# The next pair's gather between down products and scatter, and feature transposes moved behind the down products, in a mixture-of-experts layer

**Profiler page.** The page is one execution under the profiler, slowest core; times in us unless marked ns, Lnnn a source line. Parts: engine busy times, 40 slices in busy tenths (PEclk is TensorE's granted clock), DMA queues, the critical chain, the costliest instruction groups (busy, mean ns, idle before and its releaser), DMA issues.

```text
span 1168.2 us, 13591 instructions
## 1 busy us (share of the span) xinstructions
PE 1099.5 (94%) x5490; PEld 526.4 (45%) x5490; DVE 336.3 (29%) x773; ACT 206.3 (18%) x361; POOL 14.2 (1%) x27
## 2 busy tenths in 40 slices
PE   8999999999999999989899998898989898989997
PEld 6878888553443434333434343334333433343433
DVE  2256442132232222313122223131313131313223
ACT  2438781031001000101000001010101010101012
POOL 3010000000000000000000000000000000000000
PEclk9999999999999999999989999999999999999999
DMA  9814237859999999999999999999999999999993
GB/s 317 268 37 126 92 109 305 343 211 422 421 433 429 432 432 432 431 432 434 433 431 429 429 431 431 433 432 431 432 431 432 432 433 431 431 431 430 427 427 127
DMA packets 39734, 433.66 MB, mean 371 GB/s; under 512 B 3144, under 2 KB 19682, under 8 KB 23188
## 3 DMA queue, kind: packets, MB, share of 16 engines
q1 hardware_dynamic: 38144, 429.45, 87.7%
q0 software_dynamic: 960, 2.30, 0.6%
q10 hardware_dynamic: 596, 1.45, 0.4%
HBM read 432.13 MB, written 1.05 MB: 371 GB/s over the span
## 4 chain that ended last, share of the span: by engine, by line
PE 72%; DMA 23%; DVE 2%; ACT 1%; issue 1%; SPq 0%; POOL 0%; ACTq 0%; DVEq 0%; POOLq 0%
PE psum L1717 27%; PE psum L1733 14%; DMA arena<-in_w_down 13%; DMA ring<-in_w_down 7%; PE psum L1616 5%; PE psum L1566 4%; PE psum L1758 4%; PE psum L1366 2%; PE psum L1545 2%; DMA arena<-in_w_gate_up 2%; PE psum L1585 2%; PE psum L1689 2%; PE psum L1815 1%; PE psum L1326 1%; ACT kst L785 1%
## 5 line engine op out<-in xcount | busy, mean ns | idle before, releaser
L1717 PE MATMUL psum<-arena 128*64 128x512 f32 x1016 | 225.6, 597 | 4.5 <-DMA arena<-in_w_gate_up 4.4
L1717 PE MATMUL psum<-ring,arena 128*64 128x512 f32 x968 | 216.5, 600 | 6.7 <-DMA ring<-in_w_gate_up 6.7
L1209 DVE TENSOR_TENSOR h<-h,psum 128x1024 f32<-128x1024 f32 x64 | 75.2, 1217 | 418.7 <-PE psum L1758 418.7
L1717 PEld LDWEIGHTS psum<-arena 128*64 128x64 f32 x1016 | 70.4, 137 | 142.2 <-issue 134.3
L1717 PEld LDWEIGHTS psum<-ring,arena 128*64 128x64 f32 x968 | 67.5, 138 | 138.3 <-issue 134.3
L1733 PE MATMUL psum<-ring,arena 128*64 128x512 f32 x544 | 120.5, 595 | 9.8 <-DMA ring<-in_w_down 7.4
L1733 PE MATMUL psum<-arena 128*64 128x512 f32 x480 | 107.8, 602 | 9.2 <-DMA arena<-in_w_down 8.8
L1189 DVE TENSOR_TENSOR arena<-psum,biasT 128x512 f32<-128x512 f32 x64 | 43.9, 686 | 196.6 <-PE psum L1689 196.6
L775 ACT ACTIVATE arena<-arena 128x512 f32<-128x512 f32 x32 | 20.2, 630 | 413.6 <-DVE arena L1193 413.6
L1758 PE MATMUL psum<-kst,wr 64*128 64x512 f32 x256 | 63.6, 611 | 25.1 <-ACT kst L785 25.1
L1733 PEld LDWEIGHTS psum<-ring,arena 128*64 128x64 f32 x544 | 40.6, 137 | 78.0 <-issue 78.0
(11 more groups left out here) (232 smaller groups left out, 765.3 us busy)
## 6 DMA issues: line engine op xcount, KB each, us to landing
arena<-in_w_gate_up SPq DMA_DIRECT2D x28, 4096.0 KB, 27.7
ring<-in_w_gate_up SPq DMA_DIRECT2D x27, 4096.0 KB, 30.2
arena<-in_w_down SPq DMA_DIRECT2D x14, 4096.0 KB, 29.3
ring<-in_w_down SPq DMA_DIRECT2D x12, 4096.0 KB, 29.3
ring<-in_w_in SPq DMA_DIRECT2D x14, 1024.0 KB, 12.2
arena<-in_w_gate_up SPq DMA_DIRECT2D x13, 1024.0 KB, 13.9
arena<-in_w_gate_up SPq DMA_DIRECT2D x5, 2048.0 KB, 23.6
ring<-in_w_down SPq DMA_DIRECT2D x10, 1024.0 KB, 15.4
```

Of the source, the lines that this page charges most:

```text
L1209: v.tensor_tensor(half, half, banks(4 + 2 * t, 6 + 2 * t), ALU.add).then_inc(s_acc[t], 1)
L1717: ins = mm(bank[home + n][h * CAP:(h + 1) * CAP, :], xg[:, c, e * CAP:(e + 1) * CAP], w[:, h * D + n * 512:h * D + (n + 1) * 512], start=c ...
```

**Old kernel.**

| | us |
|---|---|
| median of 3 runs | 1170.92 |
| lowest, highest | 1168.32, 1171.08 |
| profiled execution | 1169.95 |
| span of its profile | 1168.2 |
| TensorE busy | 1099.5 (94%) |
| VectorE busy | 336.3 (29%) |
| ScalarE busy | 206.3 (18%) |
| chain that ended last: TensorE | 72% |
| chain that ended last: DMA | 23% |

**Task.**

```python
def expert_block(args):
    tok, e, g = args
    xb = h_pad[tok]
    gu = xb @ w_gate_up[e] + b_gate_up[e]
    x_glu, x_lin = gu[:, :D_EXPERT], gu[:, D_EXPERT:]
    x_glu = jnp.minimum(x_glu, SWIGLU_LIMIT)
    x_lin = jnp.clip(x_lin, -SWIGLU_LIMIT, SWIGLU_LIMIT)
    act = x_glu * jax.nn.sigmoid(SWIGLU_ALPHA * x_glu) * (x_lin + 1)
    yb = act @ w_down[e] + b_down[e]
    return yb * g[:, None].astype(yb.dtype)
```

**Modification.** TensorE gathers the next pair between the first expert's down product and its scatter; the second bank of the gather waits for ScalarE's copy of the down rows out of bank 1. The transposes of the next pair's first expert go between the down product and the scatter of the pair's second expert, into banks 2 and 3, and no longer into the middle of the next gate-up product; the first pair's stand ahead of the loop. A new semaphore tells TensorE when VectorE has read banks 2 and 3, and the gate-up product that writes them next waits for it. VectorE and ScalarE follow the same order: VectorE clamps the next pair's first expert before it adds the second's rows, and scales the gathered tokens before it adds the first's. Both feature halves are now read from PSUM before the first is clamped. The last pair's transposes of its first expert have gone from its gate-up product as well.

```diff
--- before.py
+++ after.py
@@ -355,7 +355,8 @@
         s_pgf = sem("gated_pick_transposed")
         s_pgt = sem("gated_pick_in_sbuf")
         s_glu = sem("glu_clamped")
-        s_lin = sem("linear_part_out_of_psum")
+        s_lin = sem("features_of_odd_expert_out_of_psum")
+        s_low = sem("features_of_even_expert_out_of_psum")
         s_sig = sem("sigmoid_ready")
         s_act = sem("activation_ready")
         s_y = sem("down_rows_in_sbuf")
@@ -787,7 +788,6 @@
             def expert_pair(tb, u, last):
                 a = tb * (2 * UNROLL) + 2 * u
                 o = 2 * EXPERT_LOADS * u
-                sigmoid(a)
                 rows_out(tb, o + 1, 2)
                 pick_out(a, 7)
                 if last:
@@ -798,6 +798,8 @@
                     rows_out(tb, o + 4, 2)
                 pick_out(a + 1, 0 if last else 7)
                 down_out(tb, o + 3 if last else o + 5)
+                if not last:
+                    sigmoid(a + 2)
 
             with sc.Fori(0, n_pass) as b:
                 rows_out(sc.snap(b * TURNS), -1, 6)
@@ -805,6 +807,7 @@
                 sc.activation(biasT[:].rearrange("p (h n) -> p h n", h=2),
                               banks(0, 2).rearrange("p (h n) -> p h n", h=2)[:, :, 0:CH * EXPERTS],
                               ACT.Copy).then_inc(s_bT, 1)
+                sigmoid(b * EXPERTS)
                 with sc.Fori(0, BIAS_TURN) as j:
                     tb = sc.snap(b * TURNS + j)
                     for u in range(UNROLL):
@@ -1141,9 +1144,9 @@
             n_pass = dve.value_load(npi[0:1, 0:1], min_val=1, max_val=SEQ // CAP)
             bias = biasT[:].rearrange("p (m e) -> p m e", e=EXPERTS)
 
-            STEPS, GATE_STEPS = 3, 4
+            STEPS, FIRST_STEPS = 3, 4 + 4
             TURN_STEPS = 2 * UNROLL * STEPS
-            PASS_STEPS = GATE_STEPS + EXPERTS * STEPS + 1
+            PASS_STEPS = FIRST_STEPS + (EXPERTS - 1) * STEPS + 1
 
             def gate_weights(mlink, b):
 
@@ -1181,18 +1184,22 @@
                 pick_pair(cols(pair + 2, 2)).then_inc(s_pick, 1)
                 dve.wait_ge(s_pick, g + 1)
 
-            def clamped(mlink, x, e):
-
-                rows = banks(4, 6).rearrange("p (m j) -> p m j", m=8)
+            def clamped(mlink, x, e, home, read=None, count=None):
+
+                rows = banks(home, home + 2).rearrange("p (m j) -> p m j", m=8)
 
                 def with_bias(dst, src, m):
                     return v.tensor_tensor(dst.rearrange("p (m j) -> p m j", m=8), src,
                                            bias[:, m:m + 8, cols(e, 1)].broadcast_to([P, 8, CAP]), ALU.add)
                 dve.wait_ge(s_tf, x + 1)
                 mlink(with_bias(glu, rows[:, :, 0:CAP], 0))
+                if read is None:
+                    mlink(with_bias(lin, rows[:, :, CAP:2 * CAP], 8))
+                else:
+                    with_bias(lin, rows[:, :, CAP:2 * CAP], 8).then_inc(read, 1)
                 v.tensor_scalar(glu, glu, 7.0, None, ALU.min).then_inc(s_glu, 1)
-                with_bias(lin, rows[:, :, CAP:2 * CAP], 8).then_inc(s_lin, 1)
-                dve.wait_ge(s_lin, x + 1)
+                if read is not None:
+                    dve.wait_ge(read, count)
                 mlink(v.tensor_scalar(lin, lin, 7.0, -7.0, ALU.min, ALU.max))
 
             def activated(mlink, x):
@@ -1216,26 +1223,32 @@
                 x = tb * (2 * UNROLL) + 2 * u
                 pair = j * (2 * UNROLL) + 2 * u
                 picks(mlink, g, pair)
-                clamped(mlink, x, pair)
-                activated(mlink, x)
                 if last:
-                    clamped(mlink, x + 1, pair + 1)
+                    clamped(mlink, x + 1, pair + 1, 4, s_lin, g + 1)
                     slot_done(dve, tb, 2 * EXPERT_LOADS * u + 2)
                     activated(mlink, x + 1)
+                    add_rows(x)
+                    add_rows(x + 1)
+                    return
+                gathered(g + 1)
                 add_rows(x)
-                if not last:
-                    gathered(g + 1)
-                    clamped(mlink, x + 1, pair + 1)
-                    activated(mlink, x + 1)
+                clamped(mlink, x + 1, pair + 1, 4, s_lin, g + 1)
+                activated(mlink, x + 1)
+                clamped(mlink, x + 2, pair + 2, 2, s_low, g + 2)
                 add_rows(x + 1)
+                activated(mlink, x + 2)
 
             with dve.Fori(0, n_pass) as b:
                 gathered(b * PAIRS)
                 mlink = expert_steps(dve.snap(b * PASS_STEPS))
+                v.memset(st[:, 51:52], 0.0).then_inc(s_low, 1)
                 gate_weights(mlink, b)
+                x = b * EXPERTS
+                clamped(mlink, x, 0, 4)
+                activated(mlink, x)
                 with dve.Fori(0, BIAS_TURN) as j:
                     tb = dve.snap(b * TURNS + j)
-                    mlink = expert_steps(dve.snap(b * PASS_STEPS + j * TURN_STEPS + GATE_STEPS))
+                    mlink = expert_steps(dve.snap(b * PASS_STEPS + j * TURN_STEPS + FIRST_STEPS))
                     for u in range(UNROLL):
                         expert_pair(mlink, tb, u, j, False)
                 for t in range(2):
@@ -1682,11 +1695,11 @@
             for n in range(2, ROT):
                 wait_emptied(pe, last_jobs[n])
 
-            def features(x):
+            def features(x, home):
 
                 pe.wait_ge(s_gl, x + 1)
                 for m in range(CH):
-                    ins = tr(bank[4 + m // 4][:, (m % 4) * P:(m % 4 + 1) * P], gl[:, m * P:(m + 1) * P], ident)
+                    ins = tr(bank[home + m // 4][:, (m % 4) * P:(m % 4 + 1) * P], gl[:, m * P:(m + 1) * P], ident)
                 ins.then_inc(s_tf, 1)
 
             def arrived(tb, o):
@@ -1766,28 +1779,27 @@
                 x = tb * (2 * UNROLL) + 2 * u
                 o = 2 * EXPERT_LOADS * u
 
-                def first_features():
-
-                    pe.wait_ge(s_pkg, g + 1)
-                    features(x)
-
-                def second_features():
+                def odd_features():
 
                     pe.wait_ge(s_acc[0], x + 1)
-                    features(x + 1)
-
-                gate_up(tb, o, 1, 2, None, first_features, ending)
+                    features(x + 1, 4)
+
+                pe.wait_ge(s_low, g + 1)
+                gate_up(tb, o, 1, 2, None, None, ending)
+                pe.wait_ge(s_pkg, g + 1)
                 pick_rows(x, 0)
                 down(tb, o + 2, x)
-                scatter(x)
                 pe.wait_ge(s_pick, g + 1)
                 gather(0)
+                pe.wait_ge(s_y, x + 1)
                 gather(1)
-                gate_up(tb, o + 3, 0, 2, g * 2 + 2, second_features)
+                scatter(x)
+                gate_up(tb, o + 3, 0, 2, g * 2 + 2, odd_features)
                 for t in range(2):
                     pe.wait_ge(s_acc[t], x + 1)
                 pick_rows(x + 1, 1)
                 down(tb, o + 5, x + 1, half_loaded[ESLOT] if ending else None)
+                features(x + 2, 2)
                 scatter(x + 1)
 
             def end_quarter(idx, q, b):
@@ -1816,12 +1829,10 @@
                                      eslot(idx)[:, (2 * j + h) * D + n * 512:(2 * j + h) * D + (n + 1) * 512],
                                      start=c == 0, stop=c == CH - 1)
                     used(ins, idx)
-                    if c == 3:
-                        pe.wait_ge(s_pkg, g + 1)
-                        features(x)
+                pe.wait_ge(s_pkg, g + 1)
                 pick_rows(x, 0)
+                features(x + 1, 4)
                 pe.wait_ge(s_act, x + 1)
-                features(x + 1)
                 idx = first + 2
                 for c in range(CH):
                     if c % 2 == 0:
@@ -1829,7 +1840,7 @@
                     ins = down_chunk(c, eslot(idx)[:, c * D:(c + 1) * D], c == 0, c == CH - 1)
                     if c % 2 == 1:
                         used(ins, idx)
-                pe.wait_ge(s_lin, x + 2)
+                pe.wait_ge(s_lin, g + 1)
                 scatter(x)
                 pick_rows(x + 1, 1, 0)
                 pe.wait_ge(s_act, x + 2)
@@ -1854,6 +1865,7 @@
                 gate_up(pe.snap(b * TURNS), -GU_LOADS, 0, 6, x, None)
                 pe.wait_ge(s_bias, 32)
                 bias_features()
+                features(x, 4)
                 parts[0] = fine
                 with pe.Fori(0, BIAS_TURN) as j:
                     tb = pe.snap(b * TURNS + j)
```

**Forecast.** The weight stream was taken to bound most of the expert stage, with TensorE setting the end behind the last load wait. 1170.9 - 2.3 = 1168.6 us, 8 times in 10 between 1166.8 and 1171.2.

**Effect.** The kernel needs nearly the same time, 0.35% less.

| | before | after |
|---|---|---|
| median, us | 1170.92 (1168.32 to 1172.91, 5 runs) | 1166.30 (1165.67 to 1167.38, 5 runs) |
| profiled execution, us | 1169.95 | 1166.38 |
| span of its profile, us | 1168.2 | 1164.6 |

The ratio is 0.9965, with a 95% interval of 0.9953 to 0.9978: 2.6 to 5.5 us less, 4.1 us in the middle. A gain of more than 0.3%, as the ratio shows it, had been given a chance of 0.26.

What follows compares the result with a forecast made beforehand.

Steps and rivals of the forecast that it cites:

- The mechanism: Over most of the expert stage the weight stream bounds; TensorE savings ahead of its last load wait are handed back.
- the three changed places: Scatters at 1065.57, 1090.79 and 1119.77 us, behind the last load wait, each to save 0.78 us.
- The rival explanation: From the experiments: TensorE's shorter path through all 32 experts frees slots sooner, speeding the stream; no chance given.
- The term that was too small: Saving at three scatters behind the last load wait: 3 x 0.78 = 2.3 us.
- The way to slower: VectorE reads banks 2 and 3 late, gate-up products stand still 3 us each: about 1174.5 us; slower had 0.06.

**Why the prediction was right, and one term too small.**

**The mechanism held.** The prediction said that the weight stream sets the time up to the down product of the 28th of 32 experts, that what TensorE saves before it is handed back, and that only the three changed places behind it count. The cause of the measured gain is that: behind the last wait for a weight load TensorE sets the end, and there three waits of 0.78 us for ScalarE's copy of the down rows are filled with work that had to be done anyway, and two gate-up products are no longer cut by transposes. From the start of the 28th expert's down product to the start of the last one the kernel took 91.4 us before and 88.6 us after. With the new order only behind that product the stretch was 88.6 us; with the new order everywhere except there it was 91.4 us, and the kernel took 1.0002 (0.9994 to 1.0011) of the time before.

**What was handed back.** Between 620 and 1020 us TensorE's waits for ScalarE ahead of the scatter fell from 11.0 us to nothing, and its waits for weight loads rose from 20.0 to 29.7 us, with the DMA share at 1.00 and 432 GB/s in both kernels. The Trainium skill, in "DMA: Bandwidth & Descriptors", section "Where 436 GB/s comes from", puts the ceiling of the 16 ports into SBUF at 435.2 GB/s. The trace agrees: at 432 GB/s the stretch has less than 1% left to gain. The rival explanation is that a shorter path of TensorE frees the slots sooner and so speeds the stream. The new order with eight more transposes per expert in the first 28 experts, 0.93 us each time, 26 us in all, refutes it as the main cause: that kernel took 1166.37 us, the new one 1166.30.

**The term that was too small.** The prediction's sum took 3 x 0.78 = 2.3 us, the idle time ahead of three scatters and nothing else. Measured in the chains it was 2.9 us: 0.86 us where the gather fills the wait and 1.00 us twice where the transposes do. Two small things were left out. A gate-up product cut in two by the transposes costs 0.15 us more than the 1.02 us of the transposes themselves: from its start to the down product 15.42 us cut, 14.25 us whole, a difference of 1.17. And a scatter that follows work at once takes 1.92 us in the chain, behind a wait 1.99 us. Together they are 2 x 0.15 + 3 x 0.07 = 0.51 us, and 2.34 + 0.51 = 2.85 us. The transposes of 1.02 us also outlast the wait of 0.78 us that they fill, but this was in the sum already, as the same 1.02 us left the middle of the next product. With the two terms the sum gives 1170.9 - 2.9 = 1168.0 us.

**The rest of the timed gain.** The timed ratio, 0.9965 (0.9953 to 0.9978), is 4.1 us in the middle, with 2.9 us inside the interval. No run ties the other 1.2 us to the order. The median of 1170.92 us came from 5 runs; in 32 later ones the kernel before had a median of 1169.54 us, 3.2 us above the new kernel's. And the start of the 28th down product, which the stream sets through the wait for its own load or for the 27th's, lay between 1055.18 and 1058.68 us in the eight traces: at 1057.70 before, at 1057.00 after, at 1058.68 with the new order everywhere but at the end, and at 1055.18 with the gather alone moved. That scatter is larger than the 0.7 us between the kernels compared, and it doesn't follow the order of the work. A part of it stood there before any changed instruction of TensorE ran. The first gate-up product, the same in all eight, frees the slots for the loads that follow it, and the first load of gate-up rows then issued came at 258.67 us with the gather alone moved, 259.79 after, 260.10 before, 260.16 with the new order everywhere but at the end and 260.94 with the added transposes (28th down product at 1057.57). The three latest issues belong to the three latest starts; why one execution is behind another at that point stays open. So the median fell 0.5 us below the range's low end of 1166.8 us by the missing 0.6 us and by this scatter between executions and samples, for which the range left too little room. One run doesn't fit smoothly: with the new order only at the end the timed gain was 1.4 us (0.1 to 2.8), while its trace showed the full 2.9 us in the stretch. Writing out the turn that it needed cost 0.5 us (-0.6 to 1.5) by itself, so a small cost of that is possible; it is not settled.

**The way to slower didn't come.** The prediction feared that TensorE would have to wait for VectorE's reads of banks 2 and 3 ahead of the next gate-up product, 3 us each time. The wait costs nothing. In the new kernel's timeline near the end (start, us, engine, what):

```profile
1064.02 1.09 PE L1702 MATMUL psum<-kst,arena 128*128 128x128 f32 x8
1064.13 0.60 ACT L786 ACTIVATE kst<-psum 128x512 f32<-128x512 f32 x1 [7.08 <-PE psum L1746]
1065.04 1.99 PE L1771 MATMUL psum<-kst,wr 64*128 64x512 f32 x8
1065.24 1.53 DVE L1192 TENSOR_TENSOR arena<-psum,biasT 128x512 f32<-128x512 f32 x2 [12.37 <-PE psum L1702]
1066.96 8.80 PE L1730 MATMUL psum<-ring,arena 128*64 128x512 f32 x40
1067.58 2.35 DVE L1216 TENSOR_TENSOR h<-h,psum 128x1024 f32<-128x1024 f32 x2
```

VectorE reads both halves from 1065.24 to 1066.77, and the gate-up product that overwrites the banks (L1730) follows the scatter at 1066.96 with no gap. ScalarE's copy (L786) is done at 1064.73, before the scatter at 1065.04 asks for it. The margin is 0.19 us between the end of the reads and the product; reads slower by more than that would make TensorE wait.

**What to carry to other kernels.**

Where a stream at its full rate feeds the kernel, count a saving on the compute engine only behind the last wait for that stream. Find that wait in the chain, then check by the rate whether a later load lands just in time, as it then takes over once the engine is faster. Here 3 of 30 places counted, 2.9 us of about 28 (an estimate: 15 gathers at the 0.86 us and 15 sets of transposes at the 1.00 us measured behind that wait). When work is moved out of the middle of a long product into a wait, count both ends: the wait that it fills and the cut that it leaves.

**What the runs showed of the hardware that was not expected.**

- The granted clock fell behind some of TensorE's waits for loads and not behind others of the same length. In the windows of 100 us from 400 to 1000 us it was 0.97 to 1.00 before and 0.95 to 1.00 after, that is, mostly 2.4 GHz with short falls to 1.2 GHz. Between 300 and 1150 us of the new kernel's trace, 13 down products or halves of gate-up products (32 matmuls, 7.09 us) began after a wait of 2.18 us or more for a load. Five of them, after waits of 2.29 to 2.37 us, took 8.78 us; the other eight, after 2.18 to 3.04 us, took their 7.09. In the kernel before it was one of eight, 8.61 us after a wait of 2.18 us. At three of the five the next down product still waited 0.48 to 0.65 us for its load, so nothing was lost there.
- The clock around the first gate-up product differs between executions. From 250 to 263 us it was 0.92 before, 0.91 with the new order everywhere but at the end and 0.89 with the added transposes, and 1.00 in the new kernel and in the other four traces, two of which have the old order there; the first gate-up product took 14.74 us before and 13.96 us after. Between 240 and 252 us, ahead of it, TensorE was busy 10.32 us in the kernel before and 10.30 us in the new one, so its own load there doesn't tell the two apart.
